# Weight slots in the order in which their buffers come free

**Profiler page.** One profiled execution on the slowest core, in us unless ns is written; L12 is line 12 of the kernel. 1 busy time (PEld: TensorE's weight loads), 2 busy tenths in 40 slices (PEclk: granted clock), 3 DMA queues, 4 the chain that ended last, 5 costly groups with the idle time before them and its releaser, 6 DMA issues.

```text
span 372.2 us, 4604 instructions; the slowest of 8 cores (361.8 to 372.2 us)
## 1 busy us (share of the span) xinstructions
PE 320.1 (86%) x1658; PEld 193.4 (52%) x1658; DVE 115.4 (31%) x190; ACT 104.4 (28%) x166; POOL 27.1 (7%) x44
## 2 busy tenths in 40 slices
PE   0226789998999999999999999999998399999673
PEld 0103546565555679837599775588963133333120
DVE  0514346527837476250333124520001201000001
ACT  1504240569755756132032013301002200000001
POOL 6000000002020206000400003000000000000000
PEclk9999899999999999999999999999999879999999
DMA  7999065997759997969999961592799999999990
GB/s 152 309 306 323 19 181 193 298 289 283 282 154 292 321 372 276 326 197 283 337 285 360 335 254 46 205 316 113 242 298 344 324 340 341 335 340 343 346 356 33
DMA packets 16118, 100.02 MB, mean 269 GB/s; under 512 B 2584, under 2 KB 2584, under 8 KB 5216
## 3 DMA queue, kind: packets, MB, share of 16 engines
q1 hardware_dynamic: 14400, 96.74, 77.9%
q0 software_dynamic: 832, 2.38, 2.1%
q10 hardware_dynamic: 864, 0.61, 1.0%
HBM read 99.46 MB, written 0.26 MB: 268 GB/s over the span
## 4 chain that ended last, share of the span: by engine, by line
PE 62%; DMA 18%; SPq 5%; DVE 5%; ACT 4%; issue 4%; DVEq 0%; ACTq 0%
PE ps L893 19%; DMA raw<-stream 14%; PE ps L883 9%; PE ps L885 8%; PE ps L884 8%; SPq L376 4%; DMA lru_raw<-lru_w 4%; PE ps L1107 4%; PE ps L1058 4%; PE ps L1016 3%; PE ps L943 2%; PE ps L1082 2%; PE ps L916 1%; PE ps L909 1%; PE ps L1123 1%
## 5 line engine op out<-in xcount | busy, mean ns | idle before, releaser
L893 PE MATMUL ps<-raw,own 128*64 128x512 f32 x160 | 38.9, 624 | 11.4 <-DMA raw<-stream 11.4
L893 PE MATMUL ps<-raw,hidden 128*64 128x512 f32 x128 | 29.8, 598 | 5.6 <-DMA raw<-stream 5.6
L893 PE MATMUL ps<-raw,u2T 128*64 128x512 f32 x128 | 29.9, 622 | 0.3 <-ACT u2T L644 0.3
L883 PE MATMUL ps<-uT,lru_hi 128*128 128x512 f32 x64 | 26.5, 414 | 3.8 <-DVE lru_lo L657 3.8
L893 PEld LDWEIGHTS ps<-raw,own 128*64 128x64 f32 x160 | 10.7, 140 | 34.2 <-issue 33.9
L885 PE MATMUL ps<-uT,lru_lo 128*128 128x512 f32 x64 | 25.4, 398 | 0.0
L884 PE MATMUL ps<-uT,lru_hi 128*128 128x512 f32 x64 | 25.4, 398 | 0.0
L745 DVE SCALAR_TENSOR_TENSOR xc<-ps,cols_sb,xc 128x511 f32<-128x511 f32 (+2 forms) x24 | 18.0, 748 | 20.1 <-ACT xc L563 18.3
L893 PEld LDWEIGHTS ps<-raw,hidden 128*64 128x64 f32 x128 | 9.0, 136 | 24.7 <-issue 24.7
L893 PEld LDWEIGHTS ps<-raw,u2T 128*64 128x64 f32 x128 | 9.6, 143 | 18.5 <-issue 18.5
L435 POOL TENSOR_TENSOR lru_x<-lru_x,lru_t 128x512 f32<-128x512 f32 x8 | 10.1, 1278 | 125.7 <-ACT lru_t L610 125.7
(11 more groups left out here) (198 smaller groups left out, 498.4 us busy)
## 6 DMA issues: line engine op xcount, KB each, us to landing
raw<-stream SPq DMA_DIRECT2D x84, 1024.0 KB, 16.3
lru_raw<-lru_w SPq DMA_DIRECT2D x8, 512.0 KB, 5.3
u<-x_win SPq DMA_DIRECT2D x4, 512.0 KB, 12.8
wri_raw<-w_ri SPq DMA_DIRECT2D x1, 1024.0 KB, 28.1
mem_in<-mem SPq DMA_DIRECT2D x2, 512.0 KB, 7.7
gate<-b_gate POOLq DMA_DIRECT2D x6, 128.0 KB, 15.0
g_mix_all<-g_mix_pre ACTq DMA_DIRECT2D x1, 512.0 KB, 8.9
g_mem_all<-g_mem POOLq DMA_DIRECT2D x1, 512.0 KB, 14.1
```

Of the source, the lines that this page charges most:

```text
L883: mm(dst, lhs(0), rhs(0), start=start, stop=False)
L893: ins = mm(ps[h * OWN:(h + 1) * OWN, bank], rows_k[:, kk], raw[BUFFER[n]][:, c:c + HALF], start=first and kk == 0, stop=last and kk == 1)
```

**Starting point.**

- time, median of 3 runs: 376.5 us (376.35 to 376.69)
- the profiled execution's own time: 373.78 us
- its span, slowest core (of 361.8 to 372.2 us): 372.2 us
- TensorE busy: 320.1 us (86%)
- VectorE, ScalarE, GpSimd busy: 31%, 28%, 7%
- moved by DMA: 100.02 MB, mean 269 GB/s
- load of a weight slot (1024 KB), median to landing: 16.3 us
- load of an LRU block (512 KB), median to landing: 5.3 us

**Reference program.**

```python
u = rms_norm(h, g_pre)
z = u @ w_in                                          # lru, q, k, v, mq, gates, forget logits
y_a = rg_lru(causal_depthwise_conv(z_lru, ...), ...)  # a scan over all rows
y_b = forgetting_attention(q, k, v, log_sigmoid(z_f + b_f))
y_c = memory_attention(mq, mem_k, mem_v)              # 256 memory rows
merged = gates[0] * (y_a @ w_pa) + gates[1] * (y_b @ w_pb) + gates[2] * (y_c @ w_pc)
h = h + rms_norm(merged @ w_o, g_post)
u2 = rms_norm(h, g_mlp_pre)
h = h + rms_norm(square(relu(u2 @ w_up)) @ w_down, g_mlp_post)
```

**Modification.** A slot takes the buffer that comes free first, by the number of the slot whose use frees it; the late buffers stand in the same comparison with a number halfway behind the slot at which their old tensor is done with. The loads are then asked for in the order of these numbers, and no longer in the order of use. The order of use, the buffers' number and places, and all compute are the same. In the list of loads this does two kinds of things. Early on, the order becomes q0, q1, lru0, q2, lru1, (w_ri,) q3, mq0, mq1, mq2, mq3, (mem,) gc0, gc1, lru2, gc2, lru3, gc3, lru4, ga0, ga1, lru5, ga2, ga3, lru6, wmk0, wmk1, lru7; before, each LRU block stood just ahead of the slots used beside it, and lru2 stood behind q3. Later, the order is the order of use, and single slots are in other buffers: up0's slot 0 is now in buffer 5 (free after pc3), with slots 1 to 3 in 13 to 15 (free after `mix`); before, slots 0 to 2 were in 13 to 15 and slot 3 in 5.

```diff
-RAW_STAGES = ((0, 8), (NUMBER["wk", 2], 2), (NUMBER["pb", 3], 3), (NUMBER["up0", 0], 3), (NUMBER["up1", 3], 2))
-LRU_STAGES = ((0, 2),)
-
-
-def ring(numbers, stages):
-    buffer, before, free, stages, count = {}, {}, [], list(stages), 0
-    for n in numbers:
-        while stages and stages[0][0] <= n:
-            more = stages.pop(0)[1]
-            free = [(None, count + b) for b in range(more)] + free
-            count += more
-        before[n], buffer[n] = free.pop(0)
-        free.append((n, buffer[n]))
-    return buffer, before
-
-
-BUFFER, BEFORE = ring(STREAMED, RAW_STAGES)
-LRU_BUFFER, LRU_BEFORE = ring(LRU_SLOTS, LRU_STAGES)
+FREE_AT_FIRST = -1.0
+LATE_BUFFERS = {8: NUMBER["gb", 2] + 0.5, 9: NUMBER["gb", 2] + 0.5, 10: NUMBER["pc", 1] + 0.5, 11: NUMBER["pc", 1] + 0.5,
+                12: NUMBER["pc", 2] + 0.5, 13: NUMBER["pc", 3] + 0.5, 14: NUMBER["pc", 3] + 0.5, 15: NUMBER["pc", 3] + 0.5,
+                16: NUMBER["wv", 3] + 0.5, 17: NUMBER["wv", 3] + 0.5}
+
+
+def assign(numbers, free_at):
+    buffer, since = {}, {}
+    for n in numbers:
+        buffer[n] = min(free_at, key=lambda b: (free_at[b], b))
+        since[n] = free_at[buffer[n]]
+        free_at[buffer[n]] = n
+    return buffer, since
+
+
+BUFFER, SINCE = assign(STREAMED, {b: LATE_BUFFERS.get(b, FREE_AT_FIRST) for b in range(18)})
+LRU_BUFFER, LRU_SINCE = assign(LRU_SLOTS, {0: FREE_AT_FIRST, 1: FREE_AT_FIRST})
+SINCE.update(LRU_SINCE)
+LOAD_ORDER = sorted(range(len(SLOTS)), key=lambda n: (SINCE[n], n))
...
             def load(n):
                 name, i = SLOTS[n]
+                if isinstance(SINCE[n], int):
+                    sp.wait_ge(slot_used, SINCE[n] + 1)
                 if name == "lru":
-                    if LRU_BEFORE[n] is not None:
-                        sp.wait_ge(slot_used, LRU_BEFORE[n] + 1)
                     b = LRU_BUFFER[n]
                     sp.dma_start(lru_raw[b][:], lru_w[i]).then_inc(lru_landed[b], 16)
                     return
                 b = BUFFER[n]
-                if BEFORE[n] is not None:
-                    sp.wait_ge(slot_used, BEFORE[n] + 1)
-                elif b in (8, 9):
+                if b in (8, 9) and USES[n] == 1:
                     sp.wait_ge(mm_done, 4)
...
-            for n in range(5):
+            for n in LOAD_ORDER[:5]:
                 load(n)
             sp.dma_start(wri_raw[:], wri_in.rearrange("p (h g n) -> p h g n", h=KD, g=2)).then_inc(wri_landed, 16)
-            for n in range(5, 10):
+            for n in LOAD_ORDER[5:10]:
                 load(n)
             for t in range(MT):
                 sp.dma_start(mem_in[:, t], mem_rows[t]).then_inc(rows_landed[NT + t], 16)
-            for n in range(10, len(SLOTS)):
+            for n in LOAD_ORDER[10:]:
                 load(n)
```

More of the change, by code:

```diff
@@ L362, in load @@
                 b = BUFFER[n]
-                if BEFORE[n] is not None:
-                    sp.wait_ge(slot_used, BEFORE[n] + 1)
-                elif b in (8, 9):
+                if b in (8, 9) and USES[n] == 1:
                     sp.wait_ge(mm_done, 4)
-                elif b in (10, 11):
+                elif b in (10, 11) and USES[n] == 1:
                     sp.wait_ge(u_hl_lo, NT - 1)
                     sp.wait_ge(u_hl_lo_pool, 1)
-                elif b == 12:
+                elif b == 12 and USES[n] == 1:
                     sp.wait_ge(ft_done, 4)
-                elif b in (13, 14, 15):
+                elif b in (13, 14, 15) and USES[n] == 1:
                     sp.wait_ge(mix_done, KD)
-                elif b in (16, 17):
+                elif b in (16, 17) and USES[n] == 1:
                     sp.wait_ge(*used("wv", 3))
```

**Outcome.** New time over old: 1.041, so slower.

| | before | after |
|---|---|---|
| median of 4 runs, us | 376.43 (375.9 to 376.69) | 392.12 (390.04 to 392.28) |
| ratio | | 1.041 (95% interval 1.033 to 1.050) |
| span of the profiled slowest core, us | 372.2 | 388.5 |
| TensorE busy, us | 320.1 | 333.9 |

The change costs 15.7 us; a fifth execution after took 393.75.

A forecast was written before the change was run, and what follows sets the result against it. TensorE was taken to set the pace for most of the run, busy 86% of the span. 10 us lost at LRU block 2's late load, less 3 gained at the end, is 7 us more: 383.5 us, range 378.5 to 388.

The forecast's parts named there:

- What bounds the early part: LRU stage: block 2's load stands behind 7 MB and lands at about 62 us, on an in-order path holding TensorE.
- the early term: LRU stage: block 2 lands at about 62 us, not 51.9, and holds TensorE: 10 us lost.
- the late term: Near the end: one 1 MB slot ahead of the mix wait takes 3.1 us out of 5.6 us of weight waits.

**Why the prediction was right in its direction and wrong in its size.**

The forecast was 383.5 us (378.5 to 388), slower than 376.4; measured were 392.1. It was added up from 10 us lost early and 3.1 us gained late. On cores compared at the same clock, over several executions on one chip, the change costs 12.1 us where the clock does not fall to 0.81 in the MLP, and 15.5 us where it does with either kernel (medians).

- **What bounds the early part: right.** The main cause of the loss is that the load of LRU block 2 now queues behind 7 MB of weights that nobody needs yet, and that ScalarE's split of it into a high and a low part stands, in program order, ahead of the copy of the forget logits' row that TensorE waits for. The load took 16.5 us and not 4.75, landing at 62.8 us (forecast: about 62), and TensorE's wait for the copy went from 1.1 to 12.8 us. With the new order of loads alone the kernel was 14.4 us slower on the four cores whose clock was least disturbed; with 5 MB and not 7 MB ahead, the wait was 6.6 us and not 13.1 in the median; with the whole change but the split moved behind the copy it was 3.1 us slower on those four cores and not some 11.3 (14.4 less the 3.1 that the later part of the change gives back on them).
- **Mis-sized: the early term, 10 us.** It measured 14.4 us. The wait itself grew by 11.7 us; then TensorE, which had been idle, ran the first 11 of LRU block 1's 24 matmuls, until 69.9 us, at a granted clock of 0.5, the lower of its two levels: the block took 7.9 us (65.18 to 73.11), against 5.7 before (54.10 to 59.79). These 2.2 us stood in no term, though the trace of before showed the same start-up after its own idle stretch (matmuls 0.43 us apart in place of 0.23, around 40 us). The same core, 0, shows both in the two traces: its MLP starts 14.1 us later (310.6 against 296.5).
- **Wrong: the late term, "3.1 us out of the 5.6".** The forecast was that one more 1 MB slot, asked for ahead of the sync engine's 21.0 us wait for the mix, the late step that frees three buffers, takes 3.1 us out of the 5.6 us for which TensorE waited for weights in the MLP. The slot was indeed ahead, and all those waits went, 5.6 us to 0.0; with the new buffers alone the four cores of the better clock gained 3.1 us. But the term took for granted that the MLP would keep its clock. On the slowest core it ran at 0.81, and the MLP took 71.8 us, where on the slowest core before it had taken 66.9 with its waits at full clock; on a core whose clock did not fall it now takes 60.6. The term measured +4.9 us where −3.1 was forecast. The slowest core is core 0 after and core 7 before, which was later already from its first weights on (it waited 11.4 us for them, core 0 after 9.3): between these two the MLP starts 11.5 us later (310.61 against 299.13), and 11.5 and 4.9 are the whole difference of the spans, 16.3 us. With 14.4 and −3.1 the forecast would have been 387.7 us, inside its range; the fall takes the time out of it.
- **Why the same fall costs more now.** The fall to 0.81 is not new: on another chip half of the cores' readings of the kernel before have it, and its slowest core ends 3.7 us later with it than without. With the change it is 9.5 us; in the medians 6.6 and 10.0. Before, the MLP waited for the weight stream anyway, so part of what TensorE lost was waiting time; now TensorE is the bound of the MLP, and a slower clock shows in full. The sizes fit: the waits that could cover a loss were 2.8 to 6.3 us over the cores of the two traces of before, and the medians differ by 3.4. That this covering is the reason is argued all the same; no run held the waits and varied the clock. Nor are the clocks of the executions behind the 376.4 us known; they are as long as those with the fall on the other chip (376.4 to 378.4), and two traced executions without it took 373.2 and 373.8.
- **Open.** Whether the change also makes the fall more frequent: 24 of 32 readings had one with the change, 28 of 56 before, on one chip and in few runs. With the new buffers alone, timed on a different chip, the four cores of its worse clock had a lower mean clock than before and seem to have given the gain back (380.2 against 377.4 us, in runs that overlap). What starts the fall was not found, and why the run with 5 MB ahead had so many long ones is not known either.

**What to carry to other kernels.**

A load that is asked for as soon as its buffer is free is not thereby early: on a queue that serves in order it delays every load behind it, here an LRU block of 0.5 MB took 16.5 us and not 4.75. So sort by when the data is needed, and let only as much go ahead of an urgent load as the stream moves before that load can be asked for; 5 MB was still too much here. Look at what an in-order engine has behind its wait for such a load: a split that is not urgent, put ahead of a copy that is, turned a late load into a TensorE that was idle for 12.8 us. When a stage changes from being bound by the stream to being bound by TensorE, price its gain at the clock that the cores really get there, and on the slowest core.

**What the runs showed of the hardware that was not expected.**

The granted clock has a value besides its two levels of 1.2 and 2.4 GHz: 0.81 of the upper one, held for 62 to 68 us to the end of the MLP with the change, and it comes in pairs: cores 0 and 1, 2 and 3, 6 and 7 had it when the change was profiled on another chip, 4 and 5 did not, and in no trace did one core of a pair have it in the MLP without the other. In the traces with parts of the change alone, all from one chip, it came in shorter stretches, of 3 to 22 us, with returns to 1.00 while TensorE was busy; with the new buffers alone cores 6 and 7 both had six, of 3.5, 7.7, 5.1, 7.5, 6.3 and 3.9 us. The Trainium skill, "TensorE: Matmul & The Clock Gate", Part 1, tells of a limiter that takes a whole die of four cores to 13/16, which is 0.81. The traces here agree with the level, not with the die: cores 4 and 5 stayed at 1.00 beside 6 and 7.

The queue was as strict as the forecast had it: TensorE's wait went from 13.1 to 6.6 us with 2 MB less ahead, 3.2 us for each MB. The Trainium skill, "DMA: Bandwidth & Descriptors", section "Queues, rings and completion order", says that each DMA engine consumes the descriptors of a ring in order; the landing of block 2 agrees, at 62.5 us with 7 MB ahead and at 55.8 us with 5 MB (medians of the cores on one chip).
